# A hybrid decoder step on eight cores: warm-up products, channel sums in pieces of 512/512/20, low parts on VectorE, small products moved

## The diff under test

- PE runs 12 products of the ones matrix with itself before its first real matmul (`WARM`).
- The channel sums are made in pieces of 512, 512 and 20 columns in banks 6 and 7 by turns; all low-rank products come after them.
- The three small ACT steps and seven small DVE steps on the recurrence parameter lambda, and the rounding of `later`, move from behind the norm to the head, between the first weights and the second x block.
- ACT rounds key units 0 and 1 ahead of the logarithms, and rounds the third group of RG weights after the exponential. DVE makes that group's low part after its first evacuation.
- The low parts of all four key units and of the low rank move from POOL to DVE. POOL keeps only the copies of the own columns.
- The token sums move behind the first eighth of the third group (`rg_main(2, 0)`); DVE no longer waits for them ahead of its low-rank products, which now sit between the second and third tap of the first convolution.
- `suffix(j - 2)` moves from the end of iteration j to behind the first eighth of `rg_main` of the next; the sixth goes behind `q(0)`.

```diff
+WARM = 12
+SUM_COLS = (slice(0, 512), slice(512, 1024), slice(1024, T))
...
-            def low_rank_lo():
-                pool.wait_ge(glrh_done, 2)
-                pool.wait_ge(*done(U_WK + NWK - 2))
-                nc.gpsimd.tensor_tensor(glr[2 * RANK:4 * RANK], glr_raw, glr[0:2 * RANK].bitcast(F32), ALU.subtract).then_inc(glrl_done, 1)
+            def low_rank_own():
                 pool.wait_ge(glrl_done, 1)
...
-            wk_lo_part(0)
-            wk_lo_part(1)
-            wk_lo_part(2)
-            low_rank_lo()
-            wk_lo_part(3)
             low_rank_own()
...
+            pe.wait_ge(set_v, 1)
+            for i in range(WARM):
+                mm(b6[:, 0:P], ones, ones, start=True, stop=True)
             pe.wait_ge(head_done, 1)
...
+            for n, c in enumerate(SUM_COLS):
+                if n == 2:
+                    pe.wait_ge(ln_done, 1)
+                mm((b6, b7)[n % 2][:, 0:c.stop - c.start], ones, rbc[:, c], start=True, stop=True).then_inc(sum_mm, 1)
+
+            pe.wait_ge(ln_done, 2)
             for k in range(KB):
...
                 low_rank(0, k)
...
+            def token_sums():
+                pe.wait_ge(glr_done, 3)
+                pe.wait_ge(r_done, 1)
...
                 for k in range(KB):
                     rg_main(j, k)
+                    if k == 0 and j > 2:
+                        suffix(j - 3)
+                    if k == 0 and j == 2:
+                        token_sums()
                 gate(j - 2, 0)
                 zg(j - 2)
                 keys(j - 2)
                 gate(j - 2, 1)
-                suffix(j - 2)
...
             q(0)
+            suffix(NPT - 2)
             keys(NPT - 1)
...
             head_part(1)
+            act.wait_ge(prm_loaded, 16)
+            a(der[:, 0:KB], allpar("lam"), ACT.Abs).then_inc(set_a, 1)
...
             head_part(1)
+            dve.wait_ge(prm_loaded, 16)
+            dve.wait_ge(set_a, 3)
...
+            step(v.tensor_scalar(dd[1], allpar("lam"), -1.0, 0.0, ALU.mult, ALU.max))
...
+            v.tensor_copy(later_r, later)
             x_lo(1)
...
-            rg_hi(2)
+            wk_hi_part(0)
+            wk_hi_part(1)
             act.wait_ge(set_v, 1)
-            for n in range(3):
+            for n, c in enumerate(SUM_COLS):
...
             a(rbc, rbc, ACT.Exp, scale=-0.5).then_inc(r_done, 1)
...
+            rg_hi(2)
...
             conv_start(0)
-            for i in range(NWK - 1):
-                wk_hi_part(i)
+            wk_hi_part(2)
...
-            rg_lo(2)
+            wk_lo(0)
+            wk_lo(1)
...
             evacuate(0)
...
+            rg_lo(2)
+            conv(0, (0, 1))
             low_rank()
-            v.tensor_copy(later_r, later)
-            conv(0)
+            conv(0, (2,))
             evacuate(1)
             columns_split(0)
+            token_factors()
+            wk_lo(2)
             conv(1)
+            low_rank_lo()
+            wk_lo(3)
             rg_lo(3)
```

More of the change, by code:

```diff
@@ L625, in _ @@
                 low_rank(1, k)
[L627 to L631, removed]
             pe.wait_ge(ext_done, 1)
@@ L635, in _ @@
                 low_rank(2, k)
+            def token_sums():
+                pe.wait_ge(glr_done, 3)
+                pe.wait_ge(r_done, 1)
+                pe.wait_ge(prm_loaded, 16)
+                for t in range(NPT):
+                    ins = mm(b7[:, NW + 2 * t:NW + 2 * t + 2], blk(rbc, t, P), ident[:, 0:2], start=True, stop=True)
+                ins.then_inc(rt_mm, 1)
             for j in range(2, KB):
@@ L921, in _ @@
             head_part(1)
+            act.wait_ge(prm_loaded, 16)
+            a(der[:, 0:KB], allpar("lam"), ACT.Abs).then_inc(set_a, 1)
+            act.wait_ge(set_a, 1)
+            a(der[:, 0:KB], der[:, 0:KB], ACT.Exp, scale=-1.0).then_inc(set_a, 1)
+            act.wait_ge(set_a, 2)
+            a(der[:, 0:KB], der[:, 0:KB], ACT.Ln, bias=1.0).then_inc(set_a, 1)
             x_hi(1)
@@ L935, in _, with wk_hi_part @@
                     a(hd(low, KB)[:, :, 0:RANK], hd(raw[SLOT[U_LOW]][:, 0:KB * RANK], KB), ACT.Copy).then_inc(low_hi, 1)
[L936 removed]
+            def wk_hi_part(i):
+                act.wait_ge(*loaded(U_WK + i))
+                a(blk(WKH, i, D), raw[SLOT[U_WK + i]], ACT.Copy).then_inc(wk_hi, 1)
+            wk_hi_part(0)
+            wk_hi_part(1)
             act.wait_ge(set_v, 1)
[L938 removed]
+            for n, c in enumerate(SUM_COLS):
                 act.wait_ge(sum_mm, n + 1)
[L940 removed]
+                a(rbc[:, c], (b6, b7)[n % 2][:, 0:c.stop - c.start], ACT.Ln, scale=1.0 / D, bias=cst[:, 0:1]).then_inc(ln_done, 1)
             act.wait_ge(ln_done, 3)
             a(rbc, rbc, ACT.Exp, scale=-0.5).then_inc(r_done, 1)
[L943 to L948 removed]
+            rg_hi(2)
             def conv_start(j):
@@ L1229, in _, with step @@
             head_part(1)
+            dve.wait_ge(prm_loaded, 16)
+            dve.wait_ge(set_a, 3)
+            n_set = [1]
+            def step(ins):
+                n_set[0] += 1
+                ins.then_inc(set_v, 1)
+                dve.wait_ge(set_v, n_set[0])
+            dd = [der[:, i * KB:(i + 1) * KB] for i in range(5)]
+            step(v.tensor_scalar(dd[1], allpar("lam"), -1.0, 0.0, ALU.mult, ALU.max))
+            step(v.tensor_tensor(dd[4], dd[0], dd[1], ALU.add))
+            step(v.tensor_scalar(dd[2], dd[4], -4.0, None, ALU.mult))
+            step(v.tensor_scalar(dd[3], dd[4], -8.0, None, ALU.mult))
+            step(v.tensor_scalar(dd[4], dd[4], 4.0, None, ALU.mult))
+            step(v.tensor_scalar(dd[0], allpar("ba"), 0.5, None, ALU.mult))
+            step(v.tensor_scalar(dd[1], allpar("bx"), 0.5, None, ALU.mult))
+            v.tensor_copy(later_r, later)
             x_lo(1)
@@ L1263, in evacuate, with conv @@
                 v.tensor_copy(ext[:, 3 + C_E:3 + C_S], prm[:, o:o + 3]).then_inc(ext_done, 1)
-            def conv(j):
-                for t in range(3):
+            def conv(j, taps=range(3)):
+                for t in taps:
                     dve.wait_ge(xb_done, j + 1)
@@ L1270, in conv @@
                                            ALU.mult, ALU.add).then_inc(xc_done, 1)
+                if 2 not in taps:
+                    return
                 e4 = ext[:, 3 + C_E - 3:3 + C_E]
@@ L1291, in low_rank, with token_factors @@
                     v.tensor_tensor(glr_raw[:, c], low_out[n], rbc[0:2 * RANK, c], ALU.mult).then_inc(glr_done, 1)
+                dve.wait_ge(low_mm, 3)
+                c = slice(2 * NW, T)
+                v.tensor_tensor(glr_raw[:, c], low_out[2], rbc[0:2 * RANK, c], ALU.mult).then_inc(glr_done, 1)
+            def token_factors():
+                dve.wait_ge(rt_mm, 1)
                 v.tensor_copy(rtok, b7[:, NW:NW + 2 * NPT]).then_inc(rt_done, 1)
```

50 lines of the change are left out of this document (9 added, 41 removed).

## The computation

```
xn = x * rsqrt(mean(x*x over channels) + 1e-6) * g1
rg, rg_y, q, k, v, g_lr, g_out, m_a, m_b = split(xn @ w_in)
h   = rglru(causal_conv4(rg))            # a scan over the columns, per channel
ya  = (h * gelu(rg_y)) @ w_branch_a
la  = log_sigmoid(g_lr @ w_gate + b_gate) / 16
o   = gated linear attention of q, k, v with decay la
yb  = (rmsnorm(o) * silu(g_out)) @ w_branch_b
x   = x + (sigmoid(m_a)*ya + sigmoid(m_b)*yb) @ w_out
x   = x + conv_ffn(rmsnorm(x))           # weights of 2*3072 and 3072 rows
y   = rmsnorm(x)
```

## Baseline

| | |
|---|---|
| median of 3 runs | 582.96 us (578.66 to 583.17) |
| profiled execution, span of the slowest core | 578.9 us (the eight cores: 569.4 to 578.9 us) |
| PE busy | 534.8 us, 92% of the span |
| DVE, ACT, POOL busy | 308.3, 271.2, 85.4 us |
| chain that ended last, by engine | PE 64%, DVE 17%, issue 7%, DMA 6%, ACT 3% |
| HBM read | 94.00 MB |

### Profiler output for the unedited kernel

The page is one execution under the profiler, slowest core; times in us unless marked ns, Lnnn a source line. Parts: engine busy times, 40 slices in busy tenths (PEclk is TensorE's granted clock), DMA queues, the critical chain, the costliest instruction groups (busy, mean ns, idle before and its releaser), DMA issues.

```text
span 578.9 us, 10641 instructions; the slowest of 8 cores (569.4 to 578.9 us)
## 1 busy us (share of the span) xinstructions
PE 534.8 (92%) x3665; PEld 494.8 (85%) x3665; DVE 308.3 (53%) x550; ACT 271.2 (47%) x441; POOL 85.4 (15%) x75
## 2 busy tenths in 40 slices
PE   4899699999998968899999999989999999999993
PEld 3888598988987768788767889989999999999992
DVE  2868978988978979780233402301134555553011
ACT  3855398888877989521134202200115555543000
POOL 5206341351340226300000000000000000000000
PEclk9999799999999998899999878999999999999997
DMA  7922120110110299622034316998998999999983
GB/s 193 326 82 83 63 83 5 43 47 10 37 52 5 91 241 348 194 84 74 2 110 145 121 61 176 274 293 254 293 294 264 292 292 282 282 279 290 290 270 37
DMA packets 28020, 96.35 MB, mean 166 GB/s; under 512 B 3240, under 2 KB 4968, under 8 KB 27968
## 3 DMA queue, kind: packets, MB, share of 16 engines
q1 hardware_dynamic: 25392, 87.13, 49.9%
q0 software_dynamic: 2000, 6.38, 3.9%
q10 hardware_dynamic: 576, 2.18, 1.2%
HBM read 94.00 MB, written 1.71 MB: 165 GB/s over the span
## 4 chain that ended last, share of the span: by engine, by line
PE 64%; DVE 17%; issue 7%; DMA 6%; ACT 3%; DVEq 1%; SPq 0%; ACTq 0%
PE banks L672 39%; PE banks L517 6%; PE banks L518 5%; PE banks L519 5%; DMA w_raw<-in_w 5%; DVE rg_xc L1269 3%; PE banks L788 3%; DVE rg_mult L1428 2%; DMA x_raw<-in_x 2%; DVE rg_ext L1260 2%; DVE gla_softplus L1392 1%; PE banks L812 1%; ACT rg_i_b L1035 1%; DVE rg_i_b L1423 1%; DVE rg_i_b L1353 1%
## 5 line engine op out<-in xcount | busy, mean ns | idle before, releaser
L672 PE MATMUL banks<-xn_own,w_raw 128*128 128x131 f32 (+1 forms) x640 | 84.4, 290 | 8.3 <-DMA w_raw<-in_w 5.9
L672 PEld LDWEIGHTS banks<-xn_own,w_raw 128*128 128x128 f32 x640 | 81.4, 202 | 10.7 <-issue 9.9
L672 PE MATMUL banks<-xn,w_raw 128*128 128x131 f32 x768 | 87.8, 275 | 0.9 <-DMA w_raw<-in_w 0.9
L672 PEld LDWEIGHTS banks<-xn,w_raw 128*128 128x128 f32 x768 | 87.1, 189 | 1.5 <-issue 1.3
L517 PE MATMUL banks<-x_hi,w_hi 128*128 128x348 f32 x192 | 64.1, 334 | 10.8 <-DVE x_lo L1224 10.3
L518 PE MATMUL banks<-x_lo,w_hi 128*128 128x348 f32 x192 | 63.4, 330 | 0.0
L519 PE MATMUL banks<-x_hi,w_lo 128*128 128x348 f32 x192 | 63.2, 329 | 0.0
L517 PEld LDWEIGHTS banks<-x_hi,w_hi 128*128 128x128 f32 x192 | 37.4, 195 | 12.5 <-issue 12.2
L672 PE MATMUL banks<-ffn_act,w_raw 128*128 128x129 f32 x384 | 44.0, 274 | 0.0
L672 PEld LDWEIGHTS banks<-ffn_act,w_raw 128*128 128x128 f32 x384 | 43.5, 191 | 0.0
L1269 DVE SCALAR_TENSOR_TENSOR rg_xc<-rg_ext,params,rg_xc 128x1044 f32<-128x1044 f32 x24 | 37.4, 1558 | 1.7
(11 more groups left out here) (287 smaller groups left out, 1068.2 us busy)
## 6 DMA issues: line engine op xcount, KB each, us to landing
w_raw<-in_w SPq DMA_DIRECT2D x155, 512.0 KB, 5.8
x_raw<-in_x SPq DMA_DIRECT2D x7, 522.0 KB, 15.8
x_tokens<-in_x_tokens POOLq DMA_DIRECT2D x4, 512.0 KB, 7.2
x_tokens<-in_x_tokens ACTq DMA_DIRECT2D x3, 512.0 KB, 17.6
rg_gate_weights<-in_rg_gates POOLq DMA_DIRECT2D x8, 128.0 KB, 3.6
w_raw<-in_w SPq DMA_DIRECT2D x2, 384.0 KB, 12.2
xn_own<-in_x_own ACTq DMA_DIRECT2D x1, 592.0 KB, 4.2
x_own<-in_x_own POOLq DMA_DIRECT2D x1, 592.0 KB, 12.0
```

The source lines that it names most:

```text
L672: ins = mm(out, blk(raw[s], k, P), rhs(k), start=first and k == 0, stop=last and k == KB - 1)
```

## Forecast, written ahead of the run

The prediction took PE, busy 92% of the span, as the bound, with a wait for DVE ahead of the first gates. Gains 5.2 + 1.9 + 0.2 - 0.2 - 0.1 = 7.0 us off 582.96 gave 576.0, range 571 to 581.

## Timing with the edit

Faster: a run takes 1.2% less time than it did.

The kernel after takes 574.93 us (median; 574.19 to 575.44), the kernel before 581.83 us (578.66 to 583.17) in the runs made beside it: a ratio of 0.9882, 95% interval 0.9848 to 0.9916, so 6.9 us or 1.2% faster. The forecast was 576.0 us, 571 to 581. Executions in which one die was slowed as a whole are left out of every ratio and time here, and the profiles of pool_low and lam_idle_no_warm, which fell in such executions, are used only up to the end of the loop.

What follows compares the result with a forecast made beforehand.

Runs made afterwards that it cites:

- pool_low: The kernel after with the five low parts (four key units, low rank) back on POOL; one counted run, 577.38 us, no ratio.
- lam_idle_no_warm: The kernel after with the lambda steps and the rounding of `later` in DVE's wait for the factor and `WARM = 0`; ratio to before 0.9848.
- fill_gap: The kernel before with 20 products of ones that nobody reads in PE's idle stretch ahead of the first gate products; ratio to before 0.9994.

## Afterwards

### What to carry to other kernels

Before you move work from a late engine to another, list what the waiting engine needs next and when: a wait removed at one consumer comes back at the next one (4.84 us at the token gate for 5.35 at the gates) unless the whole queue gets earlier; another order of the same queue won a third (2.7 of 8.07 us). Look for idle waits of the same engine to put small steps in, and take one in which the neighbour engine is quiet: the same eight operations took 2.2 us there and 3.7 beside POOL. The best kernel here does that: the change with the lambda steps in DVE's wait for the factor has a ratio of 0.9841, with fillers in the head 0.9824, about 0.4 to 0.6% under the kernel after in the central values; both intervals overlap with the kernel after's 0.9882, and the earlier end of the loop (1.6 and 2.2 us) comes from one profile each, in which S differs by 2.2 to 2.8 us between the cores (4.7 in the kernel after).

### What the runs showed of the hardware

- DVE operations of very few columns can be stretched most beside POOL: 8 columns from 0.17 to 1.06 us, 3 columns from 0.15 to 2.33, where a tap of 1044 columns went from 1.37 to 3.4 (a third of 4.12 and of 10.22).
- The length of the last wait alone does not tell TensorE's speed behind it: after 5.46 us of warm-up and six fast matmuls, 1.55 us of waiting were followed by 0.63 us for 348 columns, 1.87 us at 16.39 by 0.40, and 2.76 us at 188.68 in the kernel before by 0.47 for 512 columns. Fillers in the head's waits kept 0.32 to 0.40 on six cores of eight.
- Filler products on a waiting PE cost the path nothing that showed (fill_gap: first gate 29.14 us behind S against 29.12, with products that ended about 1 us before it).
